# A hybrid decoder layer on eight cores: decay tables spread over three engines, norms one step earlier in the second feed-forward, and tile 2's output products begun as open sums

## The chip, the cores and the metric

The kernel runs on one Trainium2 chip, on all 8 cores at once. Each core holds one prompt row of 2048 positions and 16 decode rows of 4 positions, 2112 tokens in all; nothing is exchanged between the cores. The metric is the device time in microseconds of the slowest core. TensorE has two clock levels in these traces, 1.2 and 2.4 GHz; the profile gives the granted clock as a share of 2.4 GHz.

## The reference

One layer is computed, in this order (cut to what matters):

```python
x = x + 0.5 * swiglu(rmsnorm(x, ffn1_norm), w_gate1, w_up1, w_down1)
h = rmsnorm(x, mix_norm)
proj = h @ w_in                         # -> u (512) | z (1536) | xBC (2560) | dt (24)
# S5: 32 groups, complex diagonal state of 64, scan over positions, gelu, gate
o5 = v * sigmoid(v @ s5_w_glu + b)      # v = gelu(y5)
# SSD: causal conv + silu on xBC, dt = softplus(dt_raw + bias), a = -exp(a_log)
acum = cumsum(dt * a)                   # per chunk of 128 positions
y    = cb * exp(acum_l - acum_s) @ (x*dt) + c @ state * exp(acum)
state = state * exp(acum_last) + (b * exp(acum_last - acum)) @ (x*dt)
ys   = (y + d * x) * silu(z); o_ssd = grouped_rmsnorm(ys)
x = x + concat(o5, o_ssd) @ w_out
x = x + 0.5 * swiglu(rmsnorm(x, ffn2_norm), w_gate2, w_up2, w_down2)
y = rmsnorm(x, final_norm)
```

Outputs are y and the final S5, SSD and conv states, for the prompt and for the decode rows.

## The kernel before

All is written by hand, one program for each engine, with semaphores between them; every engine runs its list in order, so whatever stands behind a waiting instruction on its engine waits too. x (float32) and h (bfloat16) stay on the chip for all 2112 tokens. The feed-forwards use tiles `FT` of 464, 464, 464, 464 and 256 tokens, the mixer tiles `TT` of 448, 384, 384, 384 and 512. The program has three phases with a barrier of all five engines (`phase_end`, `phase_wait`) after the first feed-forward and after the SSD part.

**Feed-forward** (`ffn_pe`, `ffn_act`, `ffn_dve`). The 22 columns of 128 of d_ff are done in 5 groups of 4 or 5; for each group all 5 token tiles. Each tile has G rounds `fc`: 8 gate products (L428), 8 up products (L435), Silu on ScalarE (L457), the product on VectorE (L489). The down products of the tile before (L405) stand behind round 0. In the first group the norm of the next tile is computed beside: squares on ScalarE in round 0 (`norm_sq`, L304), the sum over channels on TensorE in round 1 (`norm_pe`, L326), Ln and Exp in round 1 (`norm_rs`, L313 and L315, with a table load ahead of Ln and another ahead of the next Silu), and eight scalings on VectorE (`norm_dve`, L336), six after round 2 and two after round 3. The next tile's gate products wait for all eight.

**Decay tables** (`ssd_pe`, `ssd_act`, `ssd_dve`, `prep_pe`, `prep_dve`), at the start of the SSD phase, for each tile of `TT`: dt by TensorE (L917), softplus by ScalarE (L1047, L1049), products and the cumulative sum `acum` by VectorE (L1228 to L1230), a three-way bfloat16 split of `acum` (`H3`, L1233 to L1236) which SyncE stores to DRAM (L1440), exponentials by ScalarE (L1054 to L1062), and per-token tables `tab` and chunk decays `cdb` by TensorE (L906, L907, L911) and VectorE. SyncE loads the stored splits again as operands `LH` and `RH` (`lr_sp`, L1411, L1412; semaphore `lrl`). From these `diff_pe` (L834, L837) makes the differences acum_l - acum_s of a chunk, and ScalarE their exponential (`dec_act`). TensorE also makes the raw projections of tile 0 (L784), which VectorE copies out, the conv as four products with diagonal matrices (L799, L801; the matrices `diag` and `diagd` are made by VectorE, L1147 and L1282) and the z projections (L812). GpSimd has no arithmetic there. All five tiles' tables are done one after the other before the conv; then the main loop runs over 20 units (4 groups of heads by 5 tiles), with 68 chunks. Its first own product is L837 of unit 1.

**S5 phase** (`s5_pe` and others). Behind each of 16 S5 steps TensorE makes one of 16 partial output products, the SSD share (12 of 16 blocks of w_out) of tiles 0 and 1 (`part_pe`, L1662). Then the gelu outputs travel through DRAM (`vout_sp`, `vin_sp`), TensorE makes the gate products (L1631, L1633), ScalarE the sigmoid, VectorE the gated product (L1754), and then the output products follow for tiles 0 to 4 (L1646): 4 blocks for tiles 0 and 1, 16 for the others, in banks `ps[0]` to `ps[7]`; VectorE adds the old x (L1765, semaphore `s5x`) once all eight of a tile are there. After the last, `norm_pe(2, 0)` and the second feed-forward.

## Time and profile before

| | |
|---|---|
| time, two runs | 2015.62 and 2019.81 us, median 2017.71 |
| profiled execution | 2015.14 us, span 2014.1 us on the slowest core (2002.3 to 2014.1) |
| TensorE busy | 1717.0 us (85%) |
| VectorE, ScalarE, GpSimd busy | 1043.0, 596.6, 492.0 us |
| mean granted clock | 0.926 on that core |

Times in the rows count from the span's start. A timeline row is: start, length, engine, line, operation, output and inputs, shape, how many merged; in brackets the engine's idle time before it and what ended it.

### The profile page before, as it was taken

The page shows a single profiled execution, that of the slowest core. Times are in us where ns is not written, and L with a number is a line of the kernel's source. Part 1 is how long each engine was busy: PE and PEld are TensorE (multiplying, and loading weights), DVE is VectorE, ACT ScalarE, POOL GpSimd, SP SyncE. Part 2 cuts the span into 40 slices and gives each one's busy share as a digit, 9 for nine tenths or more (in the row PEclk, how much of TensorE's full clock was granted, in tenths as well). Part 3 has the DMA queues.
Part 4 walks back from the last instruction along what each step waited for, and adds up shares of the span by engine and source line. Part 5 has one row for each costly group of instructions (what it writes and reads, how often), then busy time and mean ns, then how long its engine had stood idle before and what let it go on. Part 6 is the DMA issues. An engine that isn't in the chain of part 4 may idle for free.

```text
span 2014.1 us, 32948 instructions; the slowest of 8 cores (2002.3 to 2014.1 us)
## 1 busy us (share of the span) xinstructions
PE 1717.0 (85%) x10555; PEld 912.4 (45%) x10580; DVE 1043.0 (52%) x2004; ACT 596.6 (30%) x1005; POOL 492.0 (24%) x628
## 2 busy tenths in 40 slices
PE   3789999999971998989989766747978999999997
PEld 1345554645431554545545332313533545555544
DVE  1443343343656586877868717856134433333455
ACT  2321111112431554545545411222033211111144
POOL 4336871001000333434435405630000000000000
PEclk8899999999985999999999886778988999999998
DMA  8705140215240544556435395481240030303012
GB/s 180 146 2 79 74 95 23 37 31 98 77 103 19 94 105 93 122 115 127 101 94 123 81 178 130 123 156 45 74 78 1 10 70 1 63 1 63 1 72 102
DMA packets 109937, 160.49 MB, mean 80 GB/s; under 512 B 16490, under 2 KB 86154, under 8 KB 109388
## 3 DMA queue, kind: packets, MB, share of 16 engines
q0 software_dynamic: 28960, 58.16, 17.9%
q1 hardware_dynamic: 79980, 98.93, 17.6%
q8 instruction: 93, 1.52, 0.3%
q10 hardware_dynamic: 832, 1.30, 0.2%
q14 instruction: 72, 0.59, 0.1%
HBM read 173.44 MB, written 43.04 MB: 107 GB/s over the span
## 4 chain that ended last, share of the span: by engine, by line
PE 70%; DVE 10%; issue 6%; DMA 6%; ACT 4%; SPq 1%; POOLq 1%; POOL 1%; DVEq 1%; ACTq 0%
PE ps L428 14%; PE ps L405 10%; PE psD L435 7%; PE ps L435 7%; PE ps L784 6%; PE psD L405 5%; PE ps L812 4%; PE ps L1646 3%; PE ps L801 3%; DVE h L336 2%; PE ps L326 1%; DMA arena<-conv 1%; DMA x<-xT 1%; PE ps L1557 1%; PE psD L1662 1%
## 5 line engine op out<-in xcount | busy, mean ns | idle before, releaser
L428 PE MATMUL ps<-h,arena 128*128 128x464 bf16 (+1 forms) x1760 | 366.9, 352 | 45.6 <-DVE h L336 41.5
L457 ACT ACTIVATE arena<-ps 128x464 f32<-128x464 f32 (+1 forms) x220 | 114.6, 522 | 686.7 <-PE ps L428 685.6
L428 PEld LDWEIGHTS ps<-h,arena 128*128 128x128 bf16 x1760 | 173.9, 100 | 200.9 <-issue 66.1
L405 PE MATMUL ps<-arena 128*128 128x464 bf16 (+1 forms) x1171 | 237.6, 345 | 7.6 <-DVE arena L489 6.3
L489 DVE TENSOR_TENSOR arena<-ps,arena 128x464 bf16<-128x464 f32 (+1 forms) x110 | 65.8, 598 | 315.8 <-PE ps L435 231.1
L489 DVE TENSOR_TENSOR arena<-psD,arena 128x464 bf16<-128x464 f32 (+1 forms) x110 | 65.7, 597 | 236.4 <-PE psD L435 213.7
L473 DVE SCALAR_TENSOR_TENSOR x<-ps,x 128x464 f32<-128x464 f32 (+1 forms) x266 | 158.5, 598 | 49.2 <-PE ps L405 31.5
L435 PE MATMUL ps<-h,arena 128*128 128x464 bf16 (+1 forms) x880 | 182.4, 352 | 0.0
L435 PE MATMUL psD<-h,arena 128*128 128x464 bf16 (+1 forms) x880 | 175.0, 342 | 0.0
L784 PE MATMUL ps<-h,arena 128*128 128x384 bf16 (+2 forms) x792 | 158.9, 351 | 14.9 <-DVE arena L1133 14.5
L360 POOL DMA_DIRECT2D arena<-ffn_wg x24 | 13.7, 572 | 617.6 <-PE ps L405 312.7
L405 PEld LDWEIGHTS ps<-arena 128*128 128x128 bf16 x1171 | 115.0, 99 | 106.6 <-issue 12.1
L405 PE MATMUL psD<-arena 128*128 128x464 bf16 (+1 forms) x589 | 128.8, 345 | 6.8 <-DVE arena L489 6.3
L435 PEld LDWEIGHTS ps<-h,arena 128*128 128x128 bf16 x880 | 88.7, 101 | 77.4 <-issue 9.7
L1342 POOL TENSOR_TENSOR arena<-arena 128x384 bf16<-128x384 bf16 (+1 forms) x68 | 56.3, 829 | 272.5 <-DVE arena L1165 268.5
L435 PEld LDWEIGHTS psD<-h,arena 128*128 128x128 bf16 x880 | 86.1, 98 | 71.0
L784 PEld LDWEIGHTS ps<-h,arena 128*128 128x128 bf16 x800 | 77.6, 99 | 79.7 <-issue 23.4
L304 ACT ACTIVATE arena<-x 128x464 bf16<-128x464 f32 (+1 forms) x160 | 80.5, 549 | 90.9 <-DVE x L473 50.1
L812 PE MATMUL ps<-h,arena 128*128 128x384 bf16 (+2 forms) x476 | 95.4, 342 | 0.2
L473 DVE SCALAR_TENSOR_TENSOR x<-psD,x 128x464 f32<-128x464 f32 (+1 forms) x134 | 80.0, 597 | 24.8 <-PE psD L405 16.3
L336 DVE SCALAR_TENSOR_TENSOR h<-x,normw_sb,arena 128x464 bf16<-128x464 f32 (+1 forms) x120 | 74.4, 683 | 27.6 <-ACT arena L315 27.6
L1356 POOL TENSOR_TENSOR arena<-x,arena 128x384 f32<-128x384 f32 x60 | 64.0, 1066 | 84.2 <-DVE x L1197 81.5
(300 smaller groups left out, 2448.3 us busy)
## 6 DMA issues: line engine op xcount, KB each, us to landing
arena<-escr SPq DMA_DIRECT2D x64, 192.0 KB, 3.6
arena<-ffn_wg POOLq DMA_DIRECT2D x20, 512.0 KB, 10.8
arena<-ffn_wu POOLq DMA_DIRECT2D x20, 512.0 KB, 13.0
arena<-ffn_wd POOLq DMA_DIRECT2D x20, 512.0 KB, 20.0
arena<-w_ssd POOLq DMA_DIRECT2D x32, 256.0 KB, 6.0
x<-xT SPq DMA_DIRECT2D x4, 1856.0 KB, 12.3
xscr<-x SPq DMA_DIRECT2D x4, 1856.0 KB, 7.1
yT<-x SPq DMA_DIRECT2D x8, 928.0 KB, 3.9
```

The source lines that it names most:

```text
L304: act.activation(out=sq[:, c, :n], in_=x[:, c, t0:t0 + n], func=AF.Square).then_inc(sem("nsq"), 1)
L336: dve.scalar_tensor_tensor(out=out, in0=x[:, c, t0:t0 + n], scalar=normw[:, w * 8 + c:w * 8 + c + 1], in1=rstd[N % 2][:, :n], op0=ALU.mult ...
L405: mm = pe.matmul(po[:, :w], wd_s[b][:, fc, dc * 128:(dc + 1) * 128], actb[T % 2][:, fc, :w], start=(fc == 0), stop=(fc == G - 1))
L428: mm = pe.matmul(pg[:, :w], wg_s[b][:, fc, kc * 128:(kc + 1) * 128], h[:, kc, t0:t0 + w], start=(kc == 0), stop=(kc == 7))
L435: mm = pe.matmul(pu[:, :w], wu_s[b][:, fc, kc * 128:(kc + 1) * 128], h[:, kc, t0:t0 + w], start=(kc == 0), stop=(kc == 7))
L457: act.activation(out=sg[n % 2][:, :w], in_=ps[n % 2][:, :w], func=AF.Silu).then_inc(sem("sgd"), 1)
L473: dve.scalar_tensor_tensor(out=x[:, dc, t0:t0 + w], in0=ps[4 + k % 3][:, :w], scalar=0.5, in1=x[:, dc, t0:t0 + w], op0=ALU.mult, op1=ALU.a ...
L489: dve.tensor_tensor(out=actb[T % 2][:, fc, :w], in0=ps[2 + n % 2][:, :w], in1=sg[n % 2][:, :w], op=ALU.mult).then_inc(sem("prod"), 1)
L784: mm = pe.matmul(bank(V, pos)[:, :n], wssd[:, cc, kc, :], h[:, kc, t0:t0 + n], start=(kc == 0), stop=(kc == 7))
L801: mm = pe.matmul(b[:, s0:n], diag[:, cc, k, :], xraw[:, cc, k:k + n - s0], start=(k == 0), stop=(k == 3))
L812: mm = pe.matmul(bank(V, pos)[:, :n], wssd[:, 5 + j, kc, :], h[:, kc, t0:t0 + n], start=(kc == 0), stop=(kc == 7))
L1356: pool.tensor_tensor(out=htmp.rearrange("p (a b) -> p a b", a=6), in0=hT.rearrange("p (a b) -> p a b", a=6), in1=bc6(cdb[:, q, 6 * g:6 * g ...
```

## The change

Four things are changed.

1. **Tables.** dt of tiles 0 to 3 and three raw projections are moved ahead of the phase barrier on TensorE. The bfloat16 split is moved from VectorE to GpSimd (`split_pool`), as are the 20 `diag` matrices of group 0 and the 12 `diagd`. `H3` and `Er` get four buffers, `cdv` and `cdx` a column range for each tile. Only tile 0's tables and the differences of chunk 0 stand ahead of the conv; tile 1's stand between conv products, and those of tiles 2 to 4 with the other differences stand behind the z projections. VectorE's and ScalarE's lists are written in matching order. The waits for constants are moved to SyncE and GpSimd ahead of the barrier.
2. **Norms in the feed-forward.** Where `norm_ahead` holds (first group; all four tiles in the second feed-forward, tiles 2 and 3 in the first) the squares stand behind the last round of the tile before, the sum on TensorE and Ln and Exp in round 0, and the scalings four after round 1 and four after round 2.
3. **Open sums.** Five of the eight output products of tile 2 get their SSD share (12 blocks each, bank `ps[3]` to `ps[7]`) ahead of the gate products, and their accumulation is left open; the S5 share of 4 blocks is added later. Tile 2 is therefore the first output tile (`ORD`).
4. **Norm of tile 0 of the second feed-forward** stands on TensorE ahead of the last output tile's products, on VectorE ahead of that tile's additions; the first gate product waits only for the addition that frees its bank.

```diff
+ORD = [2, 0, 1, 3, 4]
+    def norm_ahead(f, gi, tt):
+        return gi == 0 and tt < 4 and (f == 1 or tt >= 2)
...
-                    if fc == 1 and nb:
+                    if fc == 0 and nb and ahead:
+                        if f == 1 and tt == 0:
+                            pe.wait_ge(sem("s5x"), 40)
+                        norm_pe(*nb)
+                    if fc == 1 and nb and not ahead:
                         norm_pe(*nb)
...
-                    if fc >= 2 and nb:
+                    if nb and norm_ahead(f, gi, tt):
+                        for _ in range((0, 4, 4, 0)[fc]):
+                            norm_dve(*nb, c)
+                            c += 1
+                    elif fc >= 2 and nb:
...
+    def ssd_pe_early():
+        pe.wait_ge(sem("wdtl"), 16)
+        pe.wait_ge(sem("xadd"), 8 * 5 * NG)
+        dt_pe(0)
+        dt_pe(1)
+        for cc in range(3):
+            raw_pe(0, cc)
+        dt_pe(2)
+        dt_pe(3)
...
+    def split_pool(tt):
+        t0, n = TT[tt]
+        H, r = H3[tt % 4], res24[:, :n]
+        pool.wait_ge(sem("scn"), tt + 1)
+        if tt == 4:
+            pool.wait_ge(sem("ast"), 64)
+        pst(pool.tensor_copy(out=H[:, 0, :n], in_=acum[:, t0:t0 + n]))
+        pst(pool.tensor_tensor(out=r, in0=acum[:, t0:t0 + n], in1=H[:, 0, :n], op=ALU.subtract))
+        pst(pool.tensor_copy(out=H[:, 1, :n], in_=r))
+        pool.tensor_tensor(out=H[:, 2, :n], in0=r, in1=H[:, 1, :n], op=ALU.subtract).then_inc(sem("h3"), 1)
...
+        for dc in range(3, 8):
+            if dc == 3:
+                pe.wait_ge(sem("opa"), 16)
+            else:
+                pe.wait_ge(sem("gelu"), 32)
+            for kt in range(12):
+                w = wpre[kt] if kt < 8 else wo[kt]
+                mm = pe.matmul(ps[dc][:, :TT[2][1]], w[:, dc * 128:(dc + 1) * 128], otile(kt, 2), start=(kt == 0), stop=False)
+            mm.then_inc(sem("opp"), 1)
...
+            if at == 4:
+                pe.wait_ge(sem("s5x"), 29)
+                norm_pe(2, 0)
...
                 if m == 0:
-                    dve.wait_ge(sem("opp"), 16)
+                    dve.wait_ge(sem("opp"), 21)
```

On TensorE, at the end of the tables, there stands before (L911 is the last tile's chunk decay, L834 and L837 the differences of chunks 0 to 3, L799 and L801 the conv):

```order
L906 MATMUL ps<-arena,x 128x24
L907 MATMUL ps<-arena,x 128x24
L911 MATMUL psD<-x 128x96
L834 MATMUL psD<-arena 64x384
L837 MATMUL psD<-arena 128x384 x6
L799 MATMUL ps<-arena 128x64 x4
L801 MATMUL ps<-arena 128x384 x4
```

and now (L950 is tile 0's chunk decay, L858 the difference of chunk 0, L823 and L825 the conv, L945 the first transpose of tile 1's tables):

```order
L950 MATMUL psD<-x 128x456
L858 MATMUL psD<-arena 64x384
L823 MATMUL ps<-arena 128x64 x4
L825 MATMUL ps<-arena 128x384 x4
L823 MATMUL ps<-arena 128x64 x4
L825 MATMUL ps<-arena 128x384 x4
L823 MATMUL ps<-arena 128x64 x4
L825 MATMUL ps<-arena 128x384 x4
L945 MATMUL ps<-arena,x 128x24
```

The conv now stands behind one tile's tables and one difference, where all five tiles' and four differences stood ahead of it.

On TensorE, between the S5 steps and the gate products, now (L1772 is the last partial product, L1723 the open sums, L1736 the gate products):

```order
L1772 MATMUL psD<-x,arena 128x384 x4
L1723 MATMUL psD<-x 128x384 x8
L1723 MATMUL psD<-x,arena 128x384 x4
L1723 MATMUL psD<-x 128x384 x8
L1723 MATMUL psD<-x,arena 128x384 x4
L1723 MATMUL ps5<-x 128x384 x8
L1723 MATMUL ps5<-x,arena 128x384 x4
L1723 MATMUL ps6<-x 128x384 x8
L1723 MATMUL ps6<-x,arena 128x384 x4
L1723 MATMUL ps7<-x 128x384 x8
L1723 MATMUL ps7<-x,arena 128x384 x4
L1736 MATMUL ps0<-arena 128x64 x4
```

Sixty products have come between; before, L1631 followed at once on the last L1662.

On VectorE, at the entry into the second feed-forward, before (L1765 adds the old x, L336 scales for a norm, L489 is the product with Silu):

```order
L1765 TENSOR_TENSOR x<-arena,ps 128x512 x3
L336 SCALAR_TENSOR_TENSOR h<-x,normw_sb,arena 128x464 x8
L489 TENSOR_TENSOR arena<-ps,arena 128x464
L489 TENSOR_TENSOR arena<-psD,arena 128x464
L489 TENSOR_TENSOR arena<-ps,arena 128x464
L336 SCALAR_TENSOR_TENSOR h<-x,normw_sb,arena 128x464 x6
L489 TENSOR_TENSOR arena<-psD,arena 128x464
L336 SCALAR_TENSOR_TENSOR h<-x,normw_sb,arena 128x464 x2
```

and now (L1879 adds the old x, L507 is the product with Silu):

```order
L336 SCALAR_TENSOR_TENSOR h<-x,normw_sb,arena 128x464 x8
L1879 TENSOR_TENSOR x<-arena,ps 128x512 x3
L1879 TENSOR_TENSOR x<-arena,psD 128x512 x2
L1879 TENSOR_TENSOR x<-arena,ps 128x512 x3
L507 TENSOR_TENSOR arena<-ps,arena 128x464
L507 TENSOR_TENSOR arena<-psD,arena 128x464
L336 SCALAR_TENSOR_TENSOR h<-x,normw_sb,arena 128x464 x4
L507 TENSOR_TENSOR arena<-ps,arena 128x464
L336 SCALAR_TENSOR_TENSOR h<-x,normw_sb,arena 128x464 x4
L507 TENSOR_TENSOR arena<-psD,arena 128x464
```

The eight scalings of tile 0 have moved ahead of the last additions, and those of the next tile stand one round earlier.

## Rows read from the trace of the kernel before

**Rows 1.** The page, 40 slices of the span: TensorE's busy tenths and granted clock

```profile
PE   3789999999971998989989766747978999999997
PEclk8899999999985999999999886778988999999998
```

**Rows 2.** Who waited for whom, TensorE: us in total, times, longest us

```profile
PE ps L428 <- DVE h L336: 41.5, 11, 6.1
PE ps L906 <- ACT x L1055: 21.0, 3, 7.8
PE ps L1631 <- DMA arena<-v_scr: 18.8, 1, 18.8
PE psD L906 <- ACT x L1055: 18.0, 2, 10.9
```

**Rows 3.** Timeline of TensorE, from the barrier to the main loop

```profile
581.99 5.30 PE L917 MATMUL psD<-h,arena 128*24 128x448 bf16 x16 [6.08 <-DVEq L276]
...
614.33 0.21 PE L906 MATMUL psD<-arena,x 24*64 24x24 f32 x1 [10.88 <-ACT x L1055]
...
656.86 0.42 PE L799 MATMUL ps<-arena 128*128 128x64 bf16 x4
...
669.66 0.48 PE L837 MATMUL psD<-arena 85*128 85x384 bf16 x2
```

**Rows 4.** Timeline of VectorE, tile 0's tables

```profile
607.52 0.61 DVE L1228 SCALAR_TENSOR_TENSOR x<-x 24x448 f32<-24x448 f32 x1
...
608.78 1.08 DVE L1230 TENSOR_TENSOR_SCAN x<-x 24x448 f32<-24x448 bf16 x1
```

**Rows 5.** Timeline of ScalarE, exponential of one tile's sums

```profile
623.01 0.52 ACT L1054 ACTIVATE x<-x 24x384 bf16<-24x384 f32 x1 [8.62 <-DVE x L1245]
```

**Rows 6.** DMA issue to landing (us last), and SyncE's queue at tile 0's splits

```profile
x<-rst POOLq DMA_DIRECT2D x1, 99.0 KB, 4.8
...
612.33 1.32 SPq L1440 DMA_DIRECT2D accscr<-x  x4
...
619.55 0.74 SPq L1412 DMA_DIRECT2D arena<-accscr  x1
```

**Rows 7.** GpSimd's groups by shape: busy us, mean ns of one

```profile
L1673 POOL TENSOR_TENSOR h<-h 128x448 f32<-128x448 f32 x8 | 9.0, 1128 | 2.1 <-DMA h<-xscr 2.1
...
L598 POOL TENSOR_TENSOR arena<-arena 128x128 f32<-128x128 f32 x2 | 1.1, 563 | 0.3
...
L569 POOL CAST arena<-arena 128x256 bf16<-128x256 f32 x2 | 0.8, 396 | 0.3
```

**Rows 8.** Timeline of VectorE: norm scalings beside GpSimd's tables, and alone; additions

```profile
112.80 4.26 DVE L336 SCALAR_TENSOR_TENSOR h<-x,normw_sb,arena 128x464 bf16<-128x464 f32 x6
...
1442.18 1.48 DVE L1765 TENSOR_TENSOR x<-arena,ps 128x384 f32<-128x384 f32 x3 [18.03 <-PE ps L1646]
...
1498.62 3.76 DVE L336 SCALAR_TENSOR_TENSOR h<-x,normw_sb,arena 128x464 bf16<-128x464 f32 x6
```

**Rows 9.** Timeline of TensorE, output products and entry into the second feed-forward

```profile
1421.05 7.96 PE L1646 MATMUL ps<-x,arena 128*128 128x384 bf16 x48 [0.88 <-DVE x L1765]
...
1443.10 10.30 PE L1646 MATMUL ps<-x,arena 128*128 128x512 bf16 x47 [1.09 <-DVE x L1765]
...
1474.29 3.25 PE L326 MATMUL psD<-arena,ones_bf 128*128 128x464 bf16 x8 [3.62 <-DVE x L1765]
...
1491.60 1.73 PE L326 MATMUL ps<-arena,ones_bf 128*128 128x464 bf16 x8
...
1504.40 2.77 PE L428 MATMUL ps<-h,arena 128*128 128x464 bf16 x8 [4.80 <-DVE h L336]
...
1583.41 1.87 PE L428 MATMUL ps<-h,arena 128*128 128x256 bf16 x8 [2.73 <-DVE h L336]
```

**Rows 10.** Timeline of TensorE, first feed-forward, tiles 3 and 4

```profile
119.48 3.22 PE L428 MATMUL ps<-h,arena 128*128 128x464 bf16 x8 [5.71 <-DVE h L336]
...
143.53 1.87 PE L428 MATMUL ps<-h,arena 128*128 128x256 bf16 x8 [2.72 <-DVE h L336]
```

More of the change, by code:

```diff
@@ L933, in ssd_pe @@
         early_pe(0)
+        for tt in (2, 3, 4):
+            prep_pe(tt)
+        for i in range(1, 4):
+            diff_pe(0, i)
+        pe.wait_ge(sem("tab"), 5)
         for U in range(20):
@@ L1068, in ssd_act @@
             z_act(0, j)
+        for tt in (2, 3, 4):
+            exps_act(tt)
+        for i in range(1, 4):
+            dec_act(0, i)
         for U in range(20):
@@ L1901, in vector_program @@
         s5_dve()
-        for c in range(8):
-            norm_dve(2, 0, c)
         ffn_dve(1)
```

259 lines of the change are left out of this document (157 added, 102 removed).

## The prediction

> **What bounds the kernel now.** Read the page first: TensorE is busy 9 tenths or more in most slices, so it sets the end, and what a change is worth shows in the slices where its digit is low [rows 1]. There are four such places: the start (slices 1 to 3), slices 12 and 13 with a busy digit down to 1 and a clock digit of 5, the S5 stage (slices 23 to 28), and slices 30 and 31. Then the list of waits says who is late there [rows 2]: scalings of the norms (L336), 41.5 us in 11 waits; ScalarE's exponentials ahead of the table transposes (L906), 21.0 and 18.0 us; the gelu outputs' way through DRAM, 18.8 us in one wait. Last comes the timeline at each place. The table stage runs from 582 to 669.7 us, where the main loop's first own product starts; its tables go in series over SyncE, VectorE, ScalarE and TensorE, and the conv at 656.9 waits for all five tiles [rows 3]. All sums are made against the profiled execution, 2015.1 us (span 2014.1); it lies 2.6 us under the median of the two timed runs.
>
> **Tables: 28 us gained.** I lay the new lists out in time, with the old durations.
> (a) VectorE can't go on to the sums before `rst` has landed, 4.8 us after its issue at some 582.4, so at 587 [rows 6]. It also evicts three raw projections first. The third of them needs the bank of the first, whose eviction waits for a small load issued behind the barrier (an estimate: landed by 585.5, a little sooner than `rst`): 586.4. TensorE has then stood idle for some microseconds and runs at 1.2 GHz, where 8 products of 464 columns take 3.25 us [rows 9]. So the third eviction ends near 590.5, and the cumulative sum 2.4 us later, at 592.9, as from 607.52 to the end of L1230 [rows 4].
> (b) GpSimd makes 20 matrices of 128x128 first. No row shows this form on it; the nearest are a two-input operation of the same size, 0.56 us, and a cast of twice the size, 0.40 [rows 7]. That bounds one at 0.20 to 0.56. I take 0.45, nearer to the row of the same size: from 584 to 593. Then the split of 448 columns: two subtractions of 1.13 us and two casts of 0.40 x 448/256 = 0.70, with four waits of 0.1: 4.0 us, done at 597 to 599; I take 598.5 [rows 7].
> (c) From the split to the last load of `LH` and `RH` SyncE needed 620.3 - 612.3 = 8.0 us [rows 6]; with some 1.7 us to land (from the 4.8 us of the larger `rst` down to nothing: 0 to 4.8) the first difference can run at 608.2. That is the late input now; tile 0's tables are done near 605 by the same layout.
> (d) From the conv's start to L837 at 669.66 it took 12.8 us with z and the first chunk's transposes [rows 3]. Tile 1's tables now between add as much as falls away with the last wait, so this ends at 621.5.
> (e) ScalarE then does three exponentials for each of tiles 2 to 4, the large ones 0.52 us [rows 5], with a table load some 5 us in all; tile 4's transposes, decay and copies 3; and three differences with their exponentials, each behind the other, 1.5 each. These no longer lie ahead of the conv, but still ahead of the loop: 634.
> (f) **A new wait:** SyncE loads unit 1's `LH` and `RH` only after unit 0's last difference, since the buffers are the same. Before, the conv and z products covered that (L837 ran at once at 669.66). Now the difference comes last; three loads (some 1.4 us of issue, between L1440's 1.3 for four and twice that) and 2 us to land put L837 of unit 1 at 637.5. Behind it stand the raw products of unit 1, and with them the whole loop.
> That gives 669.7 - 637.5 = 32.2. I take off 2.6 us, because 16 raw products come at 1.2 GHz after that wait, and 2 us for GpSimd and VectorE in each other's way: six scalings take 4.26 us beside GpSimd's tables and 3.76 alone, 0.08 each [rows 8], and some 21 two-input operations of VectorE lie in the stage. **28 us.** Bounds: 36 with the small price on GpSimd and no ramp, 16 with 0.56 for each matrix, the long landings, and each of the 21 operations held up by half a GpSimd operation, 0.3 us.
> Beside that, for this step a rule: the Trainium skill (SBUF — State Buffer, section "SBUF: two separate sides") states that VectorE operations with two SBUF inputs and GpSimd operations take one port pair in turns, each for its whole length. Rows 8 show 0.08 us for each scaling and not a whole GpSimd operation. By the rule at its worst, 21 operations would each wait some 0.8 us, 17 us in all, and the stage would gain 11.
>
> **Open sums: 9.8 us gained.** 48 products of 384 columns take 7.96 us, 0.163 each [rows 9]. Sixty leave the output stage: 9.8 us. They go into the 18.8 us wait for the gelu outputs [rows 2]. At 2.4 GHz they fill half of it; at 1.2 GHz all 60 would take 19.5 and push the gate products by under 1 us. TensorE comes out of busy stretches, so I take full speed and nothing for the move. If that cover were gone they would cost the 9.8 again. VectorE's first gated product waits for them (`opp` 21), with the other 19 behind it; that ends before the sigmoid it waits for anyway. Tile 2 comes first, so its old x must be there sooner: the loads are issued at the start of the output stage and land within its 68 products (some 13 us). No cost.
>
> **Entry into the second feed-forward: 7.5 us gained.** From the end of tile 3's products, 1442.0 (1443.10 less 1.09), to the end of round 3 of the first tile, 1499.6 (1504.40 less 4.80), it took 57.6 us [rows 9]. Now: the norm's sum waits for the fifth addition of tile 3, five times 0.49 us [rows 8] and some delay, 2.7; its 8 products at full speed 1.6; a ramp, since TensorE has idled 2.7 us (at 1583.41, after 2.73, 8 products of 256 columns took 1.87 us, for 1.04 when merged rows run full: 0.8, and as much in the next eight), 2.0; tile 4, 1470.67 - 1443.10, 27.6; first addition 0.85; round 0, 16 products of 464 columns (0.163 x 464/384 = 0.197 each) 3.1; wait for the eighth addition 1.1; sum 1.6; three rounds 9.4. Together 49.9, so 7.7; I take **7.5**. Bounds 5.8 and 9.5 (ramp 4 or none). Ln, Exp and scalings of tile 0 are covered by the 27.6 us of tile 4; without that cover they would cost the 3.6 to 4.8 us waits again.
>
> **Norms in the second feed-forward: 17.7 us gained.** From the end of the norm's sum (1491.6 + 1.6 = 1493.2) to the next tile's first product at 1504.40 it is 11.2 us: table load, Ln, Exp, table load, Silu, and on VectorE eight scalings with two products between [rows 8, 9]. The change doesn't shorten this chain, since four and four scalings replace six and two; it starts it one round sooner. TensorE then has three rounds of 3.13 us ahead of it instead of two, so each wait shrinks from 4.80 to 1.7: 3.1 us on tiles 1 to 3, 9.3 in all. On tile 4 with 256 columns the 2.73 us go. After each of these waits the clock had fallen: 8 products took 2.77 us (1504.40) and 3.22 at the like place in the first feed-forward [rows 10], for 1.57, and the next eight were slow as well, about 2.2 us a tile. On tile 4 that goes (1.7). On tiles 1 to 3 it goes if 1.7 us of idleness leaves the clock up; 0.88 and 1.09 us did, 2.73 did not [rows 9]. I take 4 of 6.5. Sum 9.3 + 2.7 + 1.7 + 4.0 = **17.7**; bounds 13.7 and 20.2.
>
> **Norms in the first: 7.5 us gained.** Tiles 3 and 4 alone: 5.71 shrinks by 3.1, and its rest of 2.6 still drops the clock; 2.72 and its 1.7 of slow products go [rows 10]. Bounds 5.8 and 8.5.
>
> **Sum.** 28 + 9.8 + 7.5 + 17.7 + 7.5 = 70.5; 2015.1 - 70.5 = 1944.6, so **1945 us**. All lower ends give 51, all upper ends 84. The loop itself, the S5 steps and the other groups of the feed-forwards keep their lists.
>
> **Rivals.**
> *GpSimd and VectorE take turns.* For: GpSimd had no arithmetic in this stage, and now it has 52 operations there, with VectorE's chain beside them. Against: 0.08 us a scaling [rows 8]. The table stage gains 11, the whole 53.5: 1962. This is the skill's port rule made the mechanism (same page). 0.12.
> *The clock falls in each 1.7 us wait too,* and at the entry. Four us on the tiles and two at the entry are lost: 1951. 0.13.
> *The open sums don't fit.* If SyncE's gelu traffic or the clock pushed them behind the arrival, the gate stage would start up to 10 us late: 1955. Against: a wait of 18.8 for 9.8 of work. 0.04.
> *The tables overlap better* than my hand layout, with cheap matrices on GpSimd and quick landings: 1925 to 1931. 0.07.
> *Slower than before.* GpSimd multiplies by a scalar read per partition, a form that no row shows. Its 20 matrices and 4 split steps stand ahead of the first difference, and everything waits for that. To eat 70.5 us each of these 24 would have to cost 2.9 us more, some 3.5; at 5.5 us each the kernel would be at 2060. Against: the longest kind in rows 7 is 1.13 us. 0.02.
>
> **Chances and range.** The forecast, 1931 to 1968 with the bounds above (2015.1 less 84, and less 51 with the spread of the runs before, 4.2, on top), 0.62. The first three rivals lie inside that range too, the fourth at its edge. So the range of **1931 to 1968** holds a little over 8 in 10. Two per cent, 40 us, is about what a measurement of this kernel can tell from no change. Faster by more (under 1977): 0.94; within: 0.04 (the first rival with low bounds elsewhere); slower: 0.02.
>
> **What would show it.** L858 (chunk 0's difference) near 608, waiting for SyncE's loads and not for VectorE; L861 of unit 1 near 637 with a wait for those loads; GpSimd's matrices at 0.3 to 0.56 us. L1723 x60 inside the old wait, the gate products starting as late after the last partial product as before. A wait of some 2.7 us ahead of the norm's sum (L328), none over 1.2 us at the first gate product. Four waits of L434 for L336 in the second feed-forward: three of about 1.7 us, the fourth gone. Wrong would make it: a GpSimd form of several us; a wait of TensorE for SyncE that grows with the four store rounds now queued behind late exponentials; or a wait in the main loop that the earlier start uncovers.

## The result, and the profile after

The changed kernel took 1951.05 us in the median of 11 runs, 1942.49 at the lowest; the kernel before, measured beside it, 2015.62 at the lowest of 10. In some executions of either kernel the cores of one die or of both ran at a lower clock and took longer; every ratio, mean span and stage below leaves these out. The ratio to the kernel before is **0.9626 (0.9588 to 0.9665)**: faster. The profiled execution took 1943.87 us (span 1942.8, core 6), where the one before took 2015.14: 71.3 us less, against 70.5 forecast. The sum is right almost to the microsecond, but it hides terms that missed in both directions, so part of that nearness is luck.

The page of the changed kernel, the same two lines as in [rows 1]:

```profile
PE   3799999999976998989989764656899999999996
PEclk7899999999997999999999876978999999999998
```

The busy digit of slice 13 has gone from 1 to 6 and its clock digit from 5 to 7, and slices 30 and 31, where the second feed-forward begins, have 9 in both lines. Some of TensorE's waits (us in total, times, longest us), to be set beside [rows 2]:

```profile
PE ps L434 <- DVE h L336: 19.1, 8, 5.9
...
PE ps L1736 <- DMA arena<-v_scr: 11.8, 1, 11.8
...
PE psD L858 <- DMA arena<-accscr: 9.4, 1, 9.4
...
PE psD L328 <- DVE x L1879: 2.9, 1, 2.9
PE psD L861 <- DMA arena<-accscr: 2.9, 1, 2.9
PE ps L945 <- ACT arena L1109: 2.8, 1, 2.8
```

The scalings' 41.5 us have become 19.1, and of the exponentials' 39 there are 2.8 left (the last line). In their place stand two waits for SyncE's loads, 9.4 us at chunk 0's difference and 2.9 at unit 1's: the late input and the new wait that the forecast named.

**Table stage**, TensorE's timeline (start us, us, operation, idle before and its releaser). It begins 8.4 us sooner than in [rows 3], as the first feed-forward does:

```profile
578.73 3.14 PE L808 MATMUL ps<-h,arena 128*128 128x448 bf16 x8 [4.81 <-DVE arena L1192]
...
592.43 1.00 PE L950 MATMUL psD<-x 24*128 24x456 f32 x2 [1.04 <-DVE x L1313]
602.79 0.50 PE L858 MATMUL psD<-arena 85*64 85x384 bf16 x1 [9.36 <-DMA arena<-accscr]
...
615.10 0.41 PE L873 MATMUL ps<-arena 128*64 128x128 bf16 x4
...
618.30 0.21 PE L945 MATMUL ps<-arena,x 24*128 24x24 f32 x1 [2.76 <-ACT arena L1109]
...
630.51 0.80 PE L861 MATMUL psD<-arena 85*128 85x384 bf16 x2 [2.88 <-DMA arena<-accscr]
631.10 5.14 PE L808 MATMUL ps<-h,arena 128*128 128x384 bf16 x16
```

With 8.4 added, L858 stands at 611.2 (laid out for 608.2), the end of the first chunk's transposes at 623.9 (621.5), unit 1's L861 at 638.9 (637.5; 669.66 before), and the 16 raw products behind it take 5.14 us, twice the full-speed time. Why L858 is late stands in GpSimd's timeline:

```profile
575.76 13.65 POOL L1456 TENSOR_SCALAR arena<-arena 128x128 bf16<-128x128 bf16 x20
589.37 0.55 POOL L1443 CAST x<-x 24x448 bf16<-24x448 f32 x1
...
591.93 1.25 POOL L1446 TENSOR_TENSOR x<-x 24x448 bf16<-24x448 f32 x1
593.35 10.74 POOL L1459 TENSOR_SCALAR arena<-arena 128x128 bf16<-128x128 bf16 x12 [0.17 <-POOL x L1446]
```

Each of the 20 matrices takes 0.68 us, each of the 12 behind the split 0.90 (0.83 to 0.90 on the eight cores). VectorE's cumulative sum (L1298) was done at 585.12; the split waits 4.3 us more for GpSimd to be free. Behind it comes SyncE's queue, stores, eight more stores, and only then the loads:

```profile
593.25 1.32 SPq L1536 DMA_DIRECT2D accscr<-x  x4
...
597.04 0.30 SPq L1545 DMA_DIRECT2D escr<-x  x1
598.35 0.28 SPq L1507 DMA_DIRECT2D arena<-accscr  x1
```

**Open sums, gate and output stage**, TensorE's timeline. In [rows 2] this wait was 18.8 us and empty:

```profile
1297.67 0.81 PE L1723 MATMUL ps<-x,arena 128*128 128x384 bf16 x4
1310.25 0.37 PE L1736 MATMUL ps<-arena 128*128 128x64 bf16 x4 [11.76 <-DMA arena<-v_scr]
...
1348.06 10.24 PE L1759 MATMUL ps<-x,arena 128*128 128x384 bf16 x48 [3.84 <-ACT arena L1950]
```

The last partial product ended at 1287.85, the open sums at 1298.5: inside the wait. On this core the gate products came 22.4 us after the last partial product instead of 18.8; on the mean of the eight cores it is 19.8 for 20.1 before, so the 3.6 us are this core's own.

**Second feed-forward**, TensorE's timeline, beside [rows 9]:

```profile
1399.72 2.52 PE L328 MATMUL psD<-arena,ones_bf 128*128 128x464 bf16 x8 [2.95 <-DVE x L1879]
...
1431.77 1.73 PE L434 MATMUL ps<-h,arena 128*128 128x464 bf16 x8 [1.01 <-DVE x L1879]
...
1436.17 1.73 PE L328 MATMUL ps<-arena,ones_bf 128*128 128x464 bf16 x8 [1.11 <-DVE x L1879]
...
1448.97 1.73 PE L434 MATMUL ps<-h,arena 128*128 128x464 bf16 x8 [1.67 <-DVE h L336]
...
1471.17 1.73 PE L434 MATMUL ps<-h,arena 128*128 128x464 bf16 x8 [1.67 <-DVE h L336]
...
1493.37 1.73 PE L434 MATMUL ps<-h,arena 128*128 128x464 bf16 x8 [1.67 <-DVE h L336]
...
1513.04 1.04 PE L434 MATMUL ps<-h,arena 128*128 128x256 bf16 x8
```

The reader is to see two things: three waits of 1.67 us for 4.80, the fourth gone, and 1.73 us for the 8 products behind each of these waits. Only behind the 2.95 us at the entry they took 2.52. In the group itself the clock does not fall: the granted clock of the stretch 1447.3 to 1526.3 is 1.00, where the like stretch before (1499.6 to 1598.3) had 0.90. In the first feed-forward it is the same, beside [rows 10]:

```profile
117.17 1.73 PE L434 MATMUL ps<-h,arena 128*128 128x464 bf16 x8 [2.04 <-DVE h L336]
...
136.84 1.04 PE L434 MATMUL ps<-h,arena 128*128 128x256 bf16 x8
```

**By stage.** One core is a poor witness, so each stretch below is read off the timelines of all eight cores and averaged. A ends with the first feed-forward's last norm sum, B with the start of the loop's second raw products (the first batch that the half clock no longer touches), C with the last partial product of S5, D with the first gate product. The gate stage itself is 37.7 or 37.8 us everywhere and left out; F runs from the first output product to the end of the second feed-forward's first group, G to the end.

| kernel | A | B | C | D | F | G | span, mean |
|---|---|---|---|---|---|---|---|
| before | 573.3 | 98.0 | 648.7 | 20.1 | 215.0 | 415.8 | 2008.5 |
| e11, before again | 573.9 | 98.6 | 650.7 | 19.8 | 214.5 | 415.8 | 2010.9 |
| changed | 564.2 | 71.7 | 649.5 | 19.8 | 177.8 | 416.4 | 1937.2 |
| e5, changed again | 564.6 | 71.6 | 651.2 | 19.5 | 177.9 | 416.0 | 1938.5 |
| e1, tables alone | 573.3 | 71.9 | 652.7 | 19.7 | 214.2 | 415.6 | 1984.9 |
| e12, tables again | 572.6 | 71.9 | 650.0 | 19.5 | 216.0 | 415.5 | 1983.0 |
| e2, norms as before | 573.8 | 72.0 | 650.7 | 19.9 | 196.5 | 415.7 | 1966.3 |
| e3, no open sums | 564.7 | 71.9 | 649.8 | 19.5 | 187.1 | 415.9 | 1946.6 |
| e10, three waits | 563.9 | 71.9 | 650.9 | 19.9 | 182.5 | 415.9 | 1942.7 |
| e4, split after 13 | 563.8 | 68.2 | 651.6 | 19.5 | 178.1 | 415.9 | 1934.9 |
| e6, differences early | 563.5 | 68.2 | 649.3 | 19.8 | 177.9 | 415.2 | 1931.6 |
| e7, both | 563.0 | 64.7 | 650.4 | 19.8 | 177.7 | 415.6 | 1929.0 |
| e8, and norms sooner | 562.2 | 63.3 | 653.3 | 19.5 | 174.4 | 414.8 | 1925.3 |
| e9, and tables spread | 562.3 | 62.7 | 649.2 | 19.6 | 174.1 | 415.3 | 1921.0 |
| e13, matrices ahead | 562.5 | 64.5 | 653.0 | 19.5 | 174.3 | 415.3 | 1926.8 |

The table has one execution of each. Where there were more, their mean spans say how far one may be trusted: 1936.9 to 1944.3 in nine executions of the changed kernel (1939.5 in the mean), 1934.5 to 1934.8 in four of e4.

### The profile page after: what moved, and what is told of

Its sections match the earlier page's. It is cut to its first block, busy times and chain, and to the rows that moved or that the text cites. A ratio compares the mean times of both kernels' runs of the same rounds, so it can differ in the third digit from the quotient of the medians.

```text
span 1942.8 us, 32960 instructions; the slowest of 8 cores (1930.4 to 1942.8 us)
## 1 busy us (share of the span) xinstructions
PE 1692.7 (87%) x10555; PEld 906.8 (47%) x10580; DVE 1032.7 (53%) x1952; ACT 596.1 (31%) x1005; POOL 534.6 (28%) x680
## 3 DMA queue, kind: packets, MB, share of 16 engines
q0 software_dynamic: 28960, 58.16, 18.8%
## 4 chain that ended last, share of the span: by engine, by line
PE 69%; DVE 8%; DMA 7%; issue 6%; ACT 4%; SPq 3%; POOL 2%; POOLq 1%; DVEq 0%; ACTq 0%
PE ps L434 14%; PE ps L408 10%; PE ps L443 7%; PE psD L443 7%; PE ps L808 6%; PE psD L408 5%; PE ps L836 4%; PE ps L825 3%; PE ps L1759 3%; DVE h L336 2%; PE ps L328 1%; DMA u_scr<-arena 1%; DMA x<-xT 1%; DMA arena<-conv 1%; DVE x L1864 1%
## 5 line engine op out<-in xcount | busy, mean ns | idle before, releaser
L434 PE MATMUL ps<-h,arena 128*128 128x464 bf16 (+1 forms) x1760 | 356.4, 345 | 23.7 <-DVE h L336 19.1
L507 DVE TENSOR_TENSOR arena<-ps,arena 128x464 bf16<-128x464 f32 (+1 forms) x110 | 65.7, 597 | 267.0 <-PE ps L443 209.7
L507 DVE TENSOR_TENSOR arena<-psD,arena 128x464 bf16<-128x464 f32 (+1 forms) x110 | 65.7, 597 | 254.4 <-PE psD L443 201.9
L491 DVE SCALAR_TENSOR_TENSOR x<-ps,x 128x464 f32<-128x464 f32 (+1 forms) x266 | 158.4, 598 | 50.3 <-PE ps L408 33.0
L443 PE MATMUL ps<-h,arena 128*128 128x464 bf16 (+1 forms) x880 | 178.2, 346 | 0.0
L363 POOL DMA_DIRECT2D arena<-ffn_wg x24 | 13.7, 570 | 572.6 <-PE ps L408 279.7
L336 DVE SCALAR_TENSOR_TENSOR h<-x,normw_sb,arena 128x464 bf16<-128x464 f32 (+1 forms) x120 | 74.0, 680 | 27.7 <-ACT arena L317 27.7
## 6 DMA issues: line engine op xcount, KB each, us to landing
arena<-ffn_wd POOLq DMA_DIRECT2D x20, 512.0 KB, 19.7
```

The source lines that it names most:

```text
L336: dve.scalar_tensor_tensor(out=out, in0=x[:, c, t0:t0 + n], scalar=normw[:, w * 8 + c:w * 8 + c + 1], in1=rstd[N % 2][:, :n], op0=ALU.mult ...
L434: mm = pe.matmul(pg[:, :w], wg_s[b][:, fc, kc * 128:(kc + 1) * 128], h[:, kc, t0:t0 + w], start=(kc == 0), stop=(kc == 7))
L443: mm = pe.matmul(pu[:, :w], wu_s[b][:, fc, kc * 128:(kc + 1) * 128], h[:, kc, t0:t0 + w], start=(kc == 0), stop=(kc == 7))
L491: dve.scalar_tensor_tensor(out=x[:, dc, t0:t0 + w], in0=ps[4 + k % 3][:, :w], scalar=0.5, in1=x[:, dc, t0:t0 + w], op0=ALU.mult, op1=ALU.a ...
L507: dve.tensor_tensor(out=actb[T % 2][:, fc, :w], in0=ps[2 + n % 2][:, :w], in1=sg[n % 2][:, :w], op=ALU.mult).then_inc(sem("prod"), 1)
```

## The experiments

**e1, the tables alone.** The kernel before with the table stage's part of the diff, nothing of the rest (no new tile order, no norms ahead, no open sums); against the changed kernel it lacks

```diff
-ORD = [2, 0, 1, 3, 4]
...
-    def norm_ahead(f, gi, tt):
-        return gi == 0 and tt < 4 and (f == 1 or tt >= 2)
...
-        for dc in range(3, 8):
-            if dc == 3:
-                pe.wait_ge(sem("opa"), 16)
...
```

> The kernel before with the table part of the change alone (GpSimd's matrices and splits, the new orders of all lists in the table stage, the projections ahead of the barrier); feed-forwards, S5 and output stages as before. My theory: the two traces show the loop's second own product (L861 and its likes) 28.1 us earlier once the first feed-forward's 8.4 us are taken off, and nothing later gives this back; so 28 us faster than before, ratio 0.986 (0.983 to 0.989), and the chunk difference of unit 1 some 31 us earlier against the barrier. Rival: the main loop or the S5 stage waits for something else that runs on its own time (weights, SyncE's loads), so that the tables alone give less than 20 us (ratio over 0.990) and the full change's gain comes from the interplay.

Measured: ratio 0.9881 (0.9865 to 0.9896), 24 us. B is 71.9, that of the changed kernel (71.7): 26 us less than before in the mean of the cores (28.1 on core 6 alone, from which the expectation was taken). C was 4.0 us longer than before, which looked like a part given back.

**e11 and e12, both again**, because of that. They have no edit of their own.

> The kernel before once more, one profile, for the scatter of its stages between executions. In its first profile the stretch from the loop's second raw products to the last partial product took 648.7 us in the mean of the eight cores, in kernels with earlier tables 649.3 to 653.3. Theory A: that is scatter (transfers of the S5 stage), and this run lies anywhere between 648 and 652. Theory B: earlier tables cost the loop or the S5 stage 2 us, and this run is at 648 to 649 again.

> The kernel with the tables alone once more, one profile. Its first had 652.7 us from the loop's second raw products to the last partial product, 4.0 more than before, and gave 23.5 us in all, for 26.1 at the start of the loop. Theory A (scatter): this time the stretch is anywhere between 649 and 653. Theory B (a cost of the earlier tables): 652 to 653 again.

Measured: C is 650.7 for the kernel before and 650.0 for the tables alone, so 4.0 us more has become 0.7 less. Over all profiles C lies between 648.7 and 653.3, and between 649.5 and 651.2 for the changed kernel itself. It is scatter of the loop and the S5 stage (the wait of L1698 for `u_scr` alone was 2.6 to 10.8 us on seven cores of the changed kernel's profile, and none on the eighth), and a cost of the earlier tables, if there is one, doesn't stand out of it. The mean span of the four executions with the tables alone is 1984.2 us, for 2009.7 in the eight of the kernel before that were measured beside e1: 25.5 of the 26 us arrive. Whoever compares two single spans here can read 2 to 3 us of scatter as an effect.

**e2, the norms back at their old place.**

```diff
     def norm_ahead(f, gi, tt):
-        return gi == 0 and tt < 4 and (f == 1 or tt >= 2)
+        return False
...
-        norm_sq(2, 1)
```

> The changed kernel with the norms of both feed-forwards back at their old place (sum after round 1, squares after round 0); the first tile of the second feed-forward still has its norm beside tile 4's output products. My theory: each wait of L434 for L336 grows by one round, 3.1 us, and TensorE's first products behind it run at half the clock again, so the second feed-forward loses 19.7 us and the first 9.7: 29 us slower than the changed kernel, some 1973 us in a profiled execution, ratio to before 0.978 (0.975 to 0.981). Rival: the 8 products at half clock have another cause than the idle time ahead of them; then the waits come back, 19 us, but the products stay at 1.73 us and the kernel is at 1963.

Measured: ratio 0.9805 (0.9771 to 0.9839); mean span 29.2 us over the changed kernel's, 9.6 of it in A and 18.7 in F. The norm stretch itself, from the first tile's last round to the end of the group, is back at 98.7 us for 79.0; the entry ahead of it is 1.2 shorter, since the next norm's sum no longer waits there for the eighth addition. TensorE's timeline of this kernel:

```profile
1490.33 3.25 PE L434 MATMUL ps<-h,arena 128*128 128x464 bf16 x8 [4.81 <-DVE h L336]
...
1542.38 1.86 PE L434 MATMUL ps<-h,arena 128*128 128x256 bf16 x8 [2.73 <-DVE h L336]
```

The waits and the half clock come back together. The rival, another cause for the slow products, falls.

**e3, no open sums.**

```diff
-        for dc in range(3, 8):
...
-                mm = pe.matmul(ps[dc][:, :TT[2][1]], w[:, dc * 128:(dc + 1) * 128], otile(kt, 2), start=(kt == 0), stop=False)
-            mm.then_inc(sem("opp"), 1)
...
-                if at == 0 and dc == 3:
-                    kts = range(12, 16)
```

> The changed kernel with tile 2's output products whole in the output stage again (no open sums), tile order 2, 0, 1, 3, 4 kept. In the changed kernel the gate stage starts 22.4 us after the last partial product, in the one before 18.8; the gelu stores and loads took longer, 8.4 and 7.9 us to land for 6.6 and 6.9. Theory A: these transfers vary from one execution to the next and have nothing to do with the open sums; then the wait here stays between 18 and 23 by chance, the output stage grows by the 9.8 us of 60 products, and the kernel is some 10 us slower than the changed one (1953 profiled, ratio to before 0.968). Theory B: TensorE's products beside them, or the load of the last w_out rows, slow the transfers; then the wait is 18.8 again, and the net loss is 6 to 7 us (ratio 0.9665).

Measured: D is 19.5 us without the sums, 19.8 and 19.5 with them (the changed kernel and e5). F grows by 9.4: the output stage up to the end of tile 3's products takes 58.2 us for 48.4, 9.8 more. The mean span is 9.5 us longer in the profiled execution; a second one had 1947.3. Theory A: the sums are free, and their 9.8 us arrive whole.

**e4, GpSimd's split after 13 matrices.**

```diff
+        for m in range(20):
+            if m == 13:
+                split_pool(0)
+            cc, k = divmod(m, 4)
```

> The changed kernel with GpSimd's split of tile 0 after 13 of the 20 matrices instead of after all 20. The cumulative sum is ready at 585.1 and GpSimd comes to the split at 589.4, since its matrices take 0.68 us each. My theory: the split ends 4.2 us earlier (589.0 instead of 593.2), and with it SyncE's stores and loads and the chunk difference L858, until VectorE's copies of tile 0's tables (end 597.4) bind, which the difference waits for too: L858 at 598.6 instead of 602.8; the stage ends 3 to 4.2 us earlier, 1940 profiled, ratio to before 0.961. Rival 1: SyncE's stores, not GpSimd, are the late input, then nothing moves. Rival 2: the 7 matrices behind the split end at 593.8 and hold the conv products up, not likely as those come after 598.

Measured: B 68.2 for 71.7, 3.5 us; in the mean of the cores L858 comes 31.9 us behind the norm sum for 36.3. In the ratio, 0.9631 (0.9618 to 0.9645), it doesn't show, as that goes by the slowest core; the mean span over all executions is 1934.7 for 1939.5. GpSimd's matrices are thus on the path of the front, and the split moves the whole stage. VectorE's copies of tile 0's tables ended 27.7 us behind the norm sum and did not bind; from the end of the split to L858 it took 10.4 us, as before (10.3).

**e5, the changed kernel again.** No edit.

> The changed kernel itself once more, as the yardstick for the three that follow. Expected: ratio to before 0.9626 within 0.002; the stages, as means over the eight cores, as in its first profile: from the end of the first feed-forward's last norm sum to the first raw products of unit 1 64.45 us, to the loop's next raw products 7.27. The stretch from there to the last partial product (649.5) may differ by some us from execution to execution: it was 648.7, 649.5, 652.7, 650.7, 649.8 and 651.6 in the six profiles so far.

Measured: 0.9656 (0.9634 to 0.9678), a little above the expected band; B 71.6. The same kernel, measured twice, differs by 0.003; its stages agree to 0.4 us, but for C with 1.7.

**e6, the differences at the front.** The order of TensorE (and of ScalarE's exponentials with it), and SyncE's loads ahead of its `escr` stores:

```diff
-        diff_pe(0, 0)
-        conv_pe(0, 0)
-        conv_pe(0, 1)
-        conv_pe(0, 2)
+        for i in range(4):
+            diff_pe(0, i)
+            if i < 3:
+                conv_pe(0, i)
...
+            if tt < 2:
+                sp.wait_ge(sem("ast"), 64 * tt + 64)
+                lr_sp(tt)
```

> The changed kernel with unit 0's four chunk differences at the front (one ahead of each of the first three conv products and one behind), SyncE's loads of LH and RH of units 0 and 1 right behind their own stores (ahead of the stores of the exponentials), and VectorE's first state written only after the last of those stores. GpSimd's order as in the changed kernel. My theory: the wait of L861 of unit 1 for its loads (2.88 us) goes, since the last difference is now 15 us sooner, and with it the three differences of 1.85 us between the table products and the loop; the loads of unit 0 come some 2.6 us earlier as eight store issues no longer stand ahead. In sum from the last norm sum to unit 1's raw products 64.45 - 2.9 - 3 x 1.85 - 2.6 = 53.4 us in the mean; 11 us faster than the changed kernel, ratio to before 0.957. Rival 1: the differences between the conv products cost what they cost at the end (ScalarE's exponentials hold them up, 1.85 each), then only 5.5 is gained. Rival 2: VectorE's copies of tile 0's tables, which end 5.4 us ahead of L858, bind the front; with 2.6 this is not reached.

Measured: ratio 0.9639 (0.9616 to 0.9663), B 68.2: 3.5 us, a third of what was expected. In the mean of the cores L858 came 33.6 us behind the norm sum, 2.7 sooner, as expected, and L861 of unit 1 had no wait for its loads left. The rest is eaten by rival 1: ScalarE now does four exponentials ahead of its first Silu, and a conv product waits 2.47 us for that one's bank. On core 2, from L858 to the first z product it took 11.2 us for 7.6, and the z products took 5.79 us for 4.70.

**e7, both, with VectorE's copies first.**

```diff
-        sum_dve(1)
         tab_dve(0)
+        sum_dve(1)
```

> The same as the kernel with the differences at the front, and GpSimd's split of tile 0 after 13 matrices, and VectorE's copies of tile 0's tables ahead of tile 1's cumulative sum. The split alone gave 3.3 us in the stage (61.19 for 64.45). My theory: the gains add up, since the splits, the stores and the loads are one chain: 53.4 - 3.3 = 50.1 us in the stage, ratio to before 0.955. Rival: the front is then bound by the raw projections and VectorE's copies (tables of tile 0 ready some 31 us behind the norm sum), and less than 1.5 of the 3.3 us comes through.

Measured: ratio 0.9591 (0.9572 to 0.9609), B 64.7. The 3.5 of e4 and the 3.5 of e6 add up to the 7.0 seen. The splits, stores and loads are one chain; the expectation of 50.1 us to the raw products (57.6 measured) failed by what e6 had failed by (61.0 for 53.4).

**e8, and the norms sooner** (the first hunk is in `down_pe`).

```diff
         for dc in range(8):
+            if dc == 4 and nb:
+                norm_pe(*nb)
...
-                        for _ in range((0, 4, 4, 0)[fc]):
+                        for _ in range(((4, 4, 0, 0) if prev else (0, 4, 4, 0))[fc]):
```

> All of the table edits, and in both feed-forwards the norm's sum of the tile ahead in the middle of the down products (where there are any) instead of behind them, with four scalings after product 0 and four after product 1. My theory: the sum comes 3.1 us earlier on tiles 2 and 3 of the second feed-forward and on tile 3 of the first, the waits of 1.67, 1.67 and 2.04 us go, tile 1 of the second keeps its 1.67; 5.4 us less, the products there are at full clock already, so nothing more: ratio to before 0.952, some 1922 us. Rival: ScalarE's eight squares (0.55 us each, behind the last Silu) aren't done by the middle of the down products, TensorE waits for them there, and nothing is gained.

Measured: ratio 0.9580 (0.9560 to 0.9600). The waits of tiles 2 and 3 and of the first feed-forward's tile 3 are gone, tile 1's 1.67 stays; F is 3.3 us shorter than in e7, A 0.8 (2.0 than in the changed kernel). The theory holds, and ScalarE's squares were in time; the expected ratio of 0.952 was too low because e6 and e7 had given less than it counted on.

**e9, and the tables of tiles 2 and 3 spread.** Their transposes now stand around conv 3 and 4.

```diff
         for i in range(4):
             dec_act(0, i)
+            if i in (1, 2):
+                exps_act(i + 1)
...
-        for tt in (2, 3, 4):
-            prep_pe(tt)
+        prep_pe(4)
```

> The kernel with all table edits and the earlier norms, and the exponentials of tiles 2 and 3 moved into ScalarE's gaps between the chunk differences' exponentials (1.3 us each, of 1.2 us of work), their transposes and copies ahead of the z products; only tile 4's tables come behind z. In the kernel with all table edits, 9.1 us lie between the start of the first chunk's transposes (613.9) and those of the second (623.0): a table load, three tiles' exponentials, 2.76 us of wait, then the transposes and copies of each tile. My theory: with one tile left, about 4 us of that go, the stage is 52.7 us in the mean where that kernel had 56.7, ratio to before 0.956. Rival: VectorE's longer list ahead of tile 4's sum (two more groups of copies) makes tile 4's sum the late input, and less than 2 us is gained.

Measured: ratio **0.9568 (0.9544 to 0.9591)**, the lowest of all, though its interval overlaps that of e8; B is only 0.65 us shorter. So the expected ratio, 0.956, was met without the 4 us that it was made of. TensorE's timeline on core 3 shows why, first e8:

```profile
601.30 4.78 PE L838 MATMUL ps<-h,arena 128*128 128x448 bf16 x24
606.01 0.41 PE L875 MATMUL ps<-arena 128*64 128x128 bf16 x4
...
615.10 0.58 PE L875 MATMUL ps<-arena 128*128 128x128 bf16 x4 [0.88 <-DVE arena L1331]
```

and e9:

```profile
607.63 7.05 PE L838 MATMUL ps<-h,arena 128*128 128x448 bf16 x24
614.60 0.41 PE L875 MATMUL ps<-arena 128*64 128x128 bf16 x4
...
619.93 0.58 PE L875 MATMUL ps<-arena 128*128 128x128 bf16 x4 [0.88 <-DVE arena L1333]
```

From the first chunk's transposes to the second's it is 5.3 us for 9.1: the 4 us did go. But the 24 z products took 7.05 for 4.78 and the 16 raw products behind 5.22 for 3.90, all at the lower clock. VectorE was not the limit; the rival had the size right and the cause wrong. It was not so on every core. On cores 1, 2 and 6 of the same execution the z products ran at full speed:

```profile
603.40 4.71 PE L838 MATMUL ps<-h,arena 128*128 128x448 bf16 x24
```

(core 1), and B was 60.0 to 60.1 us, 3 to 5 less than in e8; on the other five they took 6.60 to 7.17 us, and B was 62.2 to 65.3. The mean of 0.65 us is made of these two groups. What decides which core keeps its clock, no run shows.

**e10, three lengths of wait.**

```diff
-                        for _ in range((0, 4, 4, 0)[fc]):
+                        for _ in range(((0, 4, 4, 0), (0, 2, 4, 2), (0, 1, 4, 3), (0, 4, 4, 0))[tt if f else 0][fc]):
```

> The changed kernel with the scalings of the second feed-forward handed out differently by tile, so that TensorE's wait ahead of the tile has three lengths in one run: tile 1 four and four as in the changed kernel (1.67 us), tile 2 two, four and two behind the last product (some 2.3 us), tile 3 one, four and three (some 3.0), tile 4 as before. The question is what the 8 products behind the wait take. Seen so far in this place: 1.73 us for 8 products behind 1.67 and 2.04 us of wait, 3.25 behind 4.80. My theory: the length of the wait decides, and somewhere between 2.04 and 4.80 the products fall to half the clock; behind 2.3 they still take 1.73, behind 3.0 they take 2.5 or more. Rival: the clock falls by what TensorE did in the longer stretch before, and then these stay at 1.73 at all three lengths as long as the rest is dense.

Measured, TensorE's timeline of core 0:

```profile
1453.72 1.73 PE L434 MATMUL ps<-h,arena 128*128 128x464 bf16 x8 [1.67 <-DVE h L336]
...
1476.55 2.46 PE L434 MATMUL ps<-h,arena 128*128 128x464 bf16 x8 [2.29 <-DVE h L336]
...
1501.66 3.21 PE L434 MATMUL ps<-h,arena 128*128 128x464 bf16 x8 [2.90 <-DVE h L336]
```

Behind 1.67 us the products took 1.73 us on every core, in the changed kernel's profile in all 24 waits of that length; behind 2.29 they were slow on six of eight cores (2.36 to 3.25 us) and full on two (1.73); behind 2.90 slow on seven, full on one. In the first feed-forward of the changed kernel's two profiles and of this one, tile 3's wait of 1.70 to 2.48 us left 1.73 on 22 cores, and 2.58 gave 3.03 and 3.06 on two. So the clock falls more often the longer the wait, but not at one edge: the same 2.29 us goes either way. Two 0.6 us steps of wait cost 4.7 us in F, 1.85 of it the waits and the rest the clock.

**e13, matrices ahead of the barrier.** The first loop stands in front of it, the second behind; after that come the five splits, with the loop's matrices between the last ones.

```diff
+        for m in range(12):
+            diag_pool(m)
...
+        for m in range(12, 20):
+            diag_pool(m)
+        split_pool(0)
```

> The kernel with the table edits and the earlier norms, and GpSimd's list in another order: 12 of the 20 conv matrices ahead of the barrier, where it stands idle for 99 us, the other 8 behind it, then the split of tile 0 and of tile 1 at once, and the 12 diagonal matrices of the loop four at a time behind the splits of tiles 2, 3 and 4. In the kernel before this one the chain of waits ran from the split of tile 0 over 7 and 11 matrices on GpSimd (some 14 us) to the split of tile 1, whose stores and loads unit 1's first difference waits for. My theory: the front moves as little as it did with the split after 13 matrices, but that wait goes and some 3 us of the stage with it: 59.5 us from the last norm sum to the loop's second raw products where the last kernel has 62.7, ratio to before 0.955. And the 12 matrices ahead of the barrier, where VectorE does nothing between two of TensorE's products, take 0.60 us each, the median seen so far, if their mean of 0.68 in the changed kernel came from VectorE's operations beside them; if the form itself costs 0.68, they show that there too. Rival: tile 1's split is then bound by its cumulative sum, and unit 1's difference by tile 4's tables, which gives under 1 us.

Measured: ratio 0.9574 (0.9549 to 0.9598), B 64.5: nothing gained over e9, as the rival had it, rather 1.8 us lost (the z products ran at full speed on two cores here, on three in e9). GpSimd's list, which stood in the chain of waits, was not what bound the stage once it moved: conv 3 still waited 3.43 us for ScalarE's Silu (1.94 in e9, both on core 3), tile 4's tables came no earlier. It did settle the price. GpSimd's timeline, core 3:

```profile
486.75 7.63 POOL L1422 TENSOR_SCALAR arena<-arena 128x128 bf16<-128x128 bf16 x12 [17.50 <-DMA arena<-lhc]
...
598.75 3.11 POOL L1475 TENSOR_SCALAR arena<-arena 128x128 bf16<-128x128 bf16 x4 [0.17 <-POOL x L1460]
...
612.86 2.34 POOL L1475 TENSOR_SCALAR arena<-arena 128x128 bf16<-128x128 bf16 x4 [0.17 <-POOL x L1460]
```

Four at a time when VectorE waits take 0.585 each, four beside VectorE's sums 0.78. The 12 ahead of the barrier take 0.58 to 0.66 on the eight cores, the longer ones beside VectorE's scalings; the 20 of the changed kernel 0.68 to 0.69, and its 12 beside VectorE's sums 0.83 to 0.90. What of VectorE's work it is can be read off the single matrices, all 32 on all eight cores of the changed kernel's profile. With no VectorE operation beside them they take 0.594 us in the mean (49 of them), and beside operations with at most one input in SBUF 0.594 too (48); beside operations with two inputs in SBUF 0.86, up to 1.46 (159). So 0.59 is the form's own price, and VectorE's two-input operations add 0.1 to 0.3 to the mean.

## Why the prediction was right, and where it was wrong

- **What bounds the kernel, and the total.** The places were the right ones, and what was forecast not to change (C, D, G) did not by more than its scatter. 71.3 us in the profiled execution and 71.3 in the mean of the cores, 70.5 forecast. In the mean of the cores the five terms measure 26.3 for 28, 10.2 for 9.8, 7.3 for 7.5, 19.7 for 17.7 and 9.1 for 7.5: too much in the tables and too little in the norms, which nearly cancel. That the total lies within 1 us is luck; the mechanisms are not.
- **Tables, 28 us.** 26.3 in the mean of the eight cores, 28.1 on core 6; e1 and e12 show it alone. The late input, the new wait (f) and the half clock behind it stand where they were laid out, within 1.4 to 3 us.
- **The step that failed is (b)**, GpSimd's 20 matrices: "That bounds one at 0.20 to 0.56. I take 0.45". They took 0.68, outside the bounds, 13.65 us for 9.0. The two rows that bounded them [rows 7] were of other forms; the form itself costs 0.59, above the 0.56 taken as the upper end. The split ended 4.6 us later than its own sum gave (593 and 4.0 make 597, measured 601.6); the forecast had taken 598.5 without a reason for the 1.5 more, and so L858 was only 3.0 late. e4 and e7 show that the stage hangs on it. That only 1.4 us are left at L861 of unit 1 is luck of the layout: (d) took 12.8 us for 13.3 and (e), from the end of the transposes to that of the last difference, 11.6 (615.54 to 627.10) for 12.5.
- **Contention.** The 2 us taken for it are of the right size (20 matrices at 0.09 more than alone), but it shows mostly on GpSimd (0.59 to 0.68 and 0.90), less on VectorE. Its 24x384 two-input operations took 0.54 to 0.63 us on core 6 and up to 0.90 on other cores (0.54 alone), and its 24x512 scan 1.65 in the mean of the cores (1.21 in the kernel before). The rival in which the two take turns would have given 1962. It is the port rule of the Trainium skill (SBUF — State Buffer, "SBUF: two separate sides") made the mechanism: whichever of a GpSimd operation and a VectorE operation with two SBUF inputs starts first keeps the shared ports for its whole length. Which operations collide agrees with the rule: GpSimd's matrices grew from 0.59 to 0.86 us beside VectorE's two-input operations and not at all beside its others (e13). What failed is the rival's sum: that each of VectorE's operations would wait a whole GpSimd operation doesn't show.
- **Open sums, 9.8 us.** e3 measures 9.8 in the output stage and 9.5 in the mean span. No cost, as forecast. That the gates came 3.6 us later on core 6 was scatter: over the eight cores D is 18.7 to 22.4 us before and 17.5 to 22.4 now.
- **Entry, 7.5 us.** On core 6 from 57.6 to 50.5 us, 7.1: wait 2.95 (2.7), the norm's sum 2.7 (1.6 and 2.0 of ramp), tile 4 28.3 (27.6), first addition 1.0 (0.85), the eighth's wait 1.1 (1.1). On the mean of the cores it is 57.6 to 50.3. No run takes this part out alone; it is read off the timelines.
- **Norms in the second feed-forward, 17.7 us.** 19.7 (98.7 to 79.0 us, on core 6 and in the mean); the term mis-sized is the clock's: "I take 4 of 6.5". All that was there came, as the clock held behind each of the 24 waits of 1.67 us (e10), but it was 5.8 and not 6.5: the 16 products behind the three waits of the kernel before had taken 4.82, 5.21 and 5.16 us for 3.13 each.
- **Norms in the first, 7.5 us.** A gains 9.1 and e2 loses 9.6, over the upper bound of 8.5. The step that failed: "its rest of 2.6 still drops the clock". The wait was 2.04 us (1.70 to 2.04 on the eight cores) and the clock held; four and four scalings beside GpSimd's tables took 2.70 and 2.72 us, where six and two took 4.26 and 1.70.
- **Rivals.** The clock that falls in 1.7 us waits is refuted by every row; open sums that don't fit, by D; a GpSimd form of 3.5 us, by 0.68. The better overlap was not there in this kernel, but e7 and e9 made 7 to 9 us of it.

## What to carry to other kernels

A small operation that moves to another engine is priced by that engine's row for that form. Where there is none, the nearest other form is no upper end: here it was 0.56 us, and the form took 0.59 alone and 0.68 to 0.90 beside VectorE. A wait that shrinks can pay twice, once in its length and once in the clock behind it, so a step that takes it from 4.8 to 1.7 us is worth more than the difference; and a microsecond taken out of a stretch that is already sparse can pay nothing, as on five of the eight cores in e9. The cores of one execution lay up to 12 us apart here (1930.4 to 1942.8), so compare stretches averaged over all cores, and look at the single cores before explaining a mean.

## What was not expected of the hardware

- The clock's answer to a wait is not the same on all cores: behind 2.29 us six of eight were slow, two at full speed, and in e9 three cores kept the full clock through the z products and five did not.
- GpSimd's multiplication of a 128x128 bf16 matrix by a scalar per partition takes 0.59 us alone and also beside VectorE operations with at most one SBUF input; beside those with two it takes 0.86 in the mean.
- The same kernel's stretch of loop and S5 differs by up to 2.7 us in the mean of eight cores between two executions (650.0 and 652.7 for the tables alone), and one wait for a DRAM round trip lay between none and 10.8 us on the cores of one execution.
